# Row vectors spread by a stream shuffle, the scores as four 64x64 tiles, and the conv products moved ahead on GpSimd

## The chip, the cores and the metric

One Trainium2 chip, all 8 of its cores. Each core runs the same program on its own 64 of the 512 tokens, with its own copy of every weight to read from HBM and no word to the others. The metric is the device time of the slowest core, in microseconds (us), median of several executions.

## What is computed

One layer of a decoder trunk on 512 tokens of width 1024, all in float32. Cut to what matters:

```python
h = rms_norm(x, pre_mix_g)
q, k, v, u_pool, u_conv, g_logits = split(h @ w_in)        # 512, 512, 512, 256, 512, 3072 columns
attn = softmax(q k^T / 8 + bias(distance) + causal mask) @ v      # 8 heads of 64
pool = (trailing mean of u_pool over 2/4/8/16 tokens - u_pool) @ w_group * scale
conv = silu(layer_norm(depthwise_conv31(a * sigmoid(gt)) + b_dw))  # 256 channels
gates = sigmoid(g_logits + b_gate)
merged = gates[0] * (attn @ w_attn_o) + gates[1] * (pool @ w_pool_o) + gates[2] * (conv @ w_conv_o)
x = x + rms_norm(merged @ w_out, post_mix_g)
x = x + rms_norm((silu(gt) * up) @ w_ffn_out, post_ffn_g)  # gt, up = rms_norm(x) @ w_ffn_in, 2816 wide
```

## The kernel before

**The stream of weights.** Apart from K and V, all weights reach a core as 61 chunks (`STREAM`), mostly of 1 MB: 2 for q, 2 for conv, 1 for pool, 4 each for the pool, conv and attention gates, 4 for the branch projections, 4 for `w_out`, 24 for the two FFN input matrices in three units (the last 8 of 768 KB), 10 `down` and two `down_end` of 512 KB. They go through a ring of 15 slots in SBUF. SyncE (SP) issues them in this order, each as soon as `chunk_used` says that its slot is free; TensorE (PE) waits for `ring_full` of a slot, multiplies, and raises `chunk_used`.

**A unit on TensorE.** The 64 tokens of a core fill half the columns of the array, so `halves` (L667) puts the left half of a unit's output columns in partitions 0 to 63 of a PSUM bank and the right half in 64 to 127, with two matmuls of 64 weight columns that run side by side. A float32 matmul is two instructions in the trace, so a 1 MB chunk of 2 k-tiles is 8 MATMULs. `near_unit` (L765) does the same for 96 tokens (own 64 and 32 before them) without halving.

**Order.** All five engines run an order written out by hand, with semaphores. After K and V (until 55 us in the profile) TensorE does: q, conv, transposes of q, the pad row, pool, transposes, scores, gate_pool, transposes of the probabilities, the pool groups, the mean over conv channels, gate_conv, the variance, attention times V, gate_attn, branches, `out`, FFN, down.

**Row vectors.** The gate biases, the two post-norm gains and the causal pad row are vectors along the free dimension that every partition needs. GpSimd (POOL) loads them at L322 as single rows `rows`; TensorE multiplies each by a row of ones: the pad row at L804 into bank 7, and through `row_halves` (L780) a pair for each of the three gate units (it opens the accumulation that the unit ends) and for the two gains, which ScalarE copies to `gain_mix` and `gain_ffn`.

**Scores.** VectorE (DVE) copies q into `q_bd`, block diagonal for two heads; L822 multiplies it by `kT`, one 128x128 by 128x512 matmul for each of 4 pairs. VectorE takes the row maxima (L569), ScalarE the exponentials, VectorE scales (L577). Attention times V (L856) is, for each pair and each 128 keys, a 128x128 by 128x128 matmul of which the two diagonal 64x64 blocks are used.

**The conv products.** `conv_taps` (L243) multiplies 31 shifted windows with their taps, 128x1984 elements for each of two halves of the channels. VectorE makes one half after the maxima and ahead of L577; GpSimd makes the other after the window sums of the pool branch (L326 to L336), and not before all scores are there. VectorE then sums both (L581), adds the bias (L584), and TensorE takes the mean over channels (L841), for which it waits for `y_made`.

Of the kernel before, what the change touches and what calls it, by code (L numbers as in the profile page):

```python
# [27 lines left out]
P = 128  # L28
# [36 lines left out]
R_GATE, R_MIX, R_FFN, R_PAD = 0, 6, 8, 10  # L65


# [9 lines left out]

SLOTS = 15
# [4 lines left out]
def build(nc, x_keys, w_k, w_v, stream, rows_in, vecs, pool_share, rel_bias, onehot_in, w_pool_g, out):  # L83
# [40 lines left out]
    rows = at("rows", A + 35, [3, 512])  # L124
    q_bd = at("q_bd", A + 70, [PAIRS, P])
    gain_mix = at("gain_mix", A + 74.75, [HALF])
# [5 lines left out]
    x_tok = at("x_tok", A + 41, [HALF])  # L132
# [15 lines left out]
    taps = [at("taps_0", A + 43, [OWN, CONV_K]), at("taps_1", A + 8, [OWN, CONV_K])]  # L148
# [25 lines left out]
    with ExitStack() as ctx:  # L174
        bank = [ctx.enter_context(nc.psum_tensor(f"bank{i}", [P, 512], F32)) for i in range(8)]

        def sem(name):
# [7 lines left out]
        rows_full, vecs_full, table_full, onehot_full, share_full, x_turned, pool_w_full = (  # L185
            sem("rows_full"), sem("vecs_full"), sem("table_full"), sem("onehot_full"), sem("share_full"),
# [5 lines left out]
        pool_step, ones_made, consts_made, table_one, q_bd_zeroed = (  # L192
            sem("pool_step"), sem("ones_made"), sem("consts_made"), sem("table_one"), sem("q_bd_zeroed"))

        near_made, near_read = sem("near_made"), sem("near_read")
        pad_full, far_made, gain_full, gain_spread = sem("pad_full"), sem("far_made"), sem("gain_full"), sem("gain_spread")
# [8 lines left out]
        q_moved, q_turned, q_bd_made = sem("q_moved"), sem("q_turned"), sem("q_bd_made")  # L205
        conv_moved, conv_turned, conv_sig_made = sem("conv_moved"), sem("conv_turned"), sem("conv_sig_made")
        pool_moved, pool_turned, u_pool_made = sem("pool_moved"), sem("pool_turned"), sem("u_pool_made")
        gate_made = sem("gate_made")
# [73 lines left out]
        def _(pool):  # L282
# [33 lines left out]
            pool.memset(q_bd[:, :, :], 0.0).then_inc(q_bd_zeroed, 1)  # L316
# [37 lines left out]
        def _(act):  # L354
# [48 lines left out]
            act.wait_ge(pad_full, 1)  # L403
            for p in range(PAIRS):
                act.activation(bias[:, p, NEAR_KEYS:], bank[7][:, NEAR_KEYS:], ACT.Identity,
                               bias=bias[:, p, NEAR_KEYS - 1:NEAR_KEYS]).then_inc(far_made, 1)
# [15 lines left out]
            def gate_tanh(name, i, b):  # L422

                act.wait_ge(chunk_used, AFTER[name])
                act.activation(gate[:, i, :], bank[b][:, :], ACT.Tanh, scale=0.5).then_inc(gate_made, 1)  # L425

            gate_tanh("gate_pool", 1, 1)
# [9 lines left out]
            gate_tanh("gate_conv", 2, 2)  # L437
            for i, b in enumerate(ATTN_BANK):
                act.wait_ge(attn_full, i + 1)
                heads = bank[b][:, :].rearrange("p (a c) -> p a c", a=PAIRS)  # L440
                for h in range(2):
                    r = slice(64 * h, 64 * h + 64)
                    act.activation(attnT[r, 2 * i:2 * i + 2, :], heads[r, 2 * i:2 * i + 2, r], ACT.Copy).then_inc(attnT_made, 1)
# [7 lines left out]
            gate_tanh("gate_attn", 0, 3)  # L451

            act.wait_ge(gain_full, 1)
            act.activation(gain_mix[:, :], bank[5][:, :], ACT.Copy).then_inc(gain_spread, 1)
# [9 lines left out]
            act.wait_ge(gain_full, 2)  # L464
            act.activation(gain_ffn[:, :], bank[3][:, :], ACT.Copy).then_inc(gain_spread, 1)
# [602 lines left out]
```

## Time and profile before

| | us |
|---|---|
| timed, median of 3 | 221.62 (221.44 to 222.16) |
| the profiled execution's own time | 219.48 |
| its span on the slowest core (core 3) | 217.6 |
| spans of the 8 cores | 215.9 to 217.6 |
| TensorE busy in the span | 205.1 (94%) |
| VectorE / ScalarE / GpSimd busy | 58.8 / 46.7 / 28.1 |
| read from HBM per core | 67.74 MB, 312 GB/s over the span |

"Busy" counts an engine's instructions, not its waits. The DMA line gives the mean busy share of a core's 16 DMA engines in 40 slices of the span; a chunk is split over all 16 and has landed when the last of them is done. The granted clock is a share of 2.4 GHz, TensorE's upper level; 0.50 is its lower level, 1.2 GHz.

### The profile page before, as it was taken

What the parts mean: (1) busy time and instruction counts of PE and PEld (TensorE: products, weight loads), DVE (VectorE), ACT (ScalarE), POOL (GpSimd) and SP (SyncE); (2) the same over time, 40 slices, a digit from 0 to 9 for tenths busy, and PEclk for the clock granted to TensorE, in tenths of its full rate; (3) what the DMA queues carried; (4) which work ended last, traced back from release to release, by engine and by line L of the source; (5) the groups of instructions that cost most, each with busy time, mean ns of one, the idle gap of its engine ahead of it and who ended that gap; (6) DMA issues with size and microseconds to landing.
All of it is one profiled execution on the core that took longest, in us unless ns stands there. A gap on an engine that the chain in (4) does not pass through costs nothing.

```text
span 217.6 us, 2170 instructions; the slowest of 8 cores (215.9 to 217.6 us)
## 1 busy us (share of the span) xinstructions
PE 205.1 (94%) x863; PEld 100.5 (46%) x863; DVE 58.8 (27%) x112; ACT 46.7 (21%) x93; POOL 28.1 (13%) x43
## 2 busy tenths in 40 slices
PE   7799999999999997599999998999999999999991
PEld 7578888678635434226533232233233244333320
DVE  0479642570003599500101410401011011100003
ACT  3679243210604511401301021201001011100001
POOL 7000793100300570001000000101000000000001
PEclk9999999999999999679888888678888888888886
DMA  5999999999899999999999999999999999999701
GB/s 133 277 314 349 352 337 349 340 328 319 280 320 355 328 343 324 342 349 346 351 331 346 348 339 339 333 336 334 355 346 314 332 356 339 345 339 340 252 17 48
DMA packets 12870, 68.15 MB, mean 313 GB/s; under 512 B 1747, under 2 KB 2748, under 8 KB 6076
## 3 DMA queue, kind: packets, MB, share of 16 engines
q1 hardware_dynamic: 12224, 67.78, 92.6%
q0 software_dynamic: 256, 0.09, 0.4%
q10 hardware_dynamic: 380, 0.14, 0.3%
q8 instruction: 7, 0.11, 0.2%
q14 instruction: 3, 0.02, 0.1%
HBM read 67.74 MB, written 0.27 MB: 312 GB/s over the span
## 4 chain that ended last, share of the span: by engine, by line
PE 55%; issue 30%; DVE 9%; DMA 2%; POOL 1%; ACT 1%; POOLq 0%; DVEq 0%; SPq 0%
PE bank L667 22%; PE bank L765 5%; PE bank L707 4%; PE bank L710 4%; PE bank L713 3%; PE bank L697 3%; PE bank L698 3%; PE bank L699 3%; DVE taps L243 3%; DMA kv_raw<-in_w_k_dram 2%; PE bank L856 2%; DVE y_conv L581 2%; PE bank L822 2%; PE bank L780 1%; DVE prob L577 1%
## 5 line engine op out<-in xcount | busy, mean ns | idle before, releaser
L667 PE MATMUL bank<-ring,xT 128*64 128x512 f32 (+1 forms) x192 | 48.2, 672 | 0.2 <-DVE xT L635 0.2
L667 PEld LDWEIGHTS bank<-ring,xT 128*64 128x64 f32 x192 | 16.2, 160 | 29.8 <-issue 29.8
L667 PE MATMUL bank<-ring,h_own 128*64 128x512 f32 (+1 forms) x128 | 27.8, 592 | 0.0
L667 PE MATMUL bank<-ring,ffT 128*64 128x512 f32 x88 | 23.6, 701 | 0.0
L667 PEld LDWEIGHTS bank<-ring,h_own 128*64 128x64 f32 x128 | 9.5, 147 | 18.8 <-issue 17.8
L508 DVE TENSOR_TENSOR kv_lo<-kv_raw,kv_hi 128x512 fp32r<-128x512 f32 x16 | 13.3, 837 | 17.0 <-ACT kv_hi L368 16.8
L667 PEld LDWEIGHTS bank<-ring,ffT 128*64 128x64 f32 x88 | 7.0, 156 | 14.8 <-issue 14.8
L368 ACT ACTIVATE kv_hi<-kv_raw 128x512 fp32r<-128x512 f32 x16 | 10.0, 628 | 15.9 <-PE bank L699 6.8
L697 PE MATMUL bank<-kv_hi,x_hi 128*128 128x512 f32 x32 | 13.1, 409 | 0.0
L699 PE MATMUL bank<-kv_hi,x_lo 128*128 128x512 f32 x32 | 12.5, 390 | 0.0
L698 PE MATMUL bank<-kv_lo,x_hi 128*128 128x512 f32 x32 | 12.5, 390 | 0.0
L707 PE MATMUL bank<-x_hi,kv_hi 128*128 128x512 f32 x32 | 9.7, 428 | 1.3 <-ACT kv_hi L368 1.3
L765 PE MATMUL bank<-ring,h_own 128*96 128x512 f32 (+1 forms) x32 | 10.8, 490 | 0.0
L710 PE MATMUL bank<-x_hi,kv_lo 128*128 128x512 f32 x32 | 9.2, 412 | 0.0
L314 POOL TENSOR_TENSOR ss<-ss,sq 128x512 f32<-128x512 f32 x6 | 9.1, 1512 | 0.5
L473 ACT ACTIVATE ff_tanh<-bank,stat 128x512 f32<-128x512 f32 (+1 forms) x3 | 2.0, 652 | 32.0 <-PE bank L667 20.8
L351 POOL TENSOR_TENSOR stat<-stat 128x1 f32<-128x1 f32 x1 | 0.6, 568 | 63.6 <-DVE stat L619 63.6
L667 PE MATMUL bank<-ring,mixT 128*64 128x512 f32 x32 | 8.6, 702 | 0.0
L713 PE MATMUL bank<-x_lo,kv_hi 128*128 128x512 f32 x32 | 8.6, 390 | 0.0
L707 PEld LDWEIGHTS bank<-x_hi,kv_hi 128*128 128x128 f32 x32 | 6.3, 204 | 3.2 <-issue 2.0
L765 PEld LDWEIGHTS bank<-ring,h_own 128*96 128x96 f32 x32 | 5.1, 163 | 5.6 <-issue 4.9
L425 ACT ACTIVATE gate<-bank 128x512 f32<-128x512 f32 x3 | 1.8, 598 | 26.4 <-PE bank L667 26.4
(158 smaller groups left out, 202.8 us busy)
## 6 DMA issues: line engine op xcount, KB each, us to landing
ring<-in_down_dram SPq DMA_DIRECT2D x10, 1024.0 KB, 21.7
ring<-in_ff_gate_dram SPq DMA_DIRECT2D x8, 1024.0 KB, 15.2
ring<-in_ff_up_dram SPq DMA_DIRECT2D x8, 1024.0 KB, 14.5
ring<-in_gate_pool_dram SPq DMA_DIRECT2D x4, 1024.0 KB, 31.6
ring<-in_gate_conv_dram SPq DMA_DIRECT2D x4, 1024.0 KB, 30.7
ring<-in_gate_attn_dram SPq DMA_DIRECT2D x4, 1024.0 KB, 22.0
ring<-in_branch_dram SPq DMA_DIRECT2D x4, 1024.0 KB, 21.1
ring<-in_out_dram SPq DMA_DIRECT2D x4, 1024.0 KB, 18.2
```

What stands on the lines that cost most here:

```text
L243: return engine.tensor_tensor(taps[c][:, :, :], windows, w, ALU.mult)
L314: pool.tensor_tensor(ss[:, :], ss[:, :], sq[:, k, :], ALU.add).then_inc(sq_added, 1)
L368: act.activation(kv_hi[:, i % KV_STAGE, :], kv_raw[:, i, :], ACT.Copy).then_inc(w_hi_made, 1)
L508: dve.tensor_tensor(kv_lo[:, i, :], kv_raw[:, i, :], kv_hi[:, i % KV_STAGE, :].bitcast(F32), ALU.subtract)\
L667: ins = pe.matmul(dst[64 * h:64 * h + 64, 0:n], lhsT, w[:, h * n:(h + 1) * n], start=start, stop=stop)
L697: pe.matmul(dst, a_hi, b_hi, start=start, stop=False)
L698: pe.matmul(dst, a_hi, b_lo, start=False, stop=False)
L699: return pe.matmul(dst, a_lo, b_hi, start=False, stop=stop)
L707: pe.matmul(bank[p][:, :], w_hi[p], x_hi[:, k, :], start=k == 0, stop=False)
L710: pe.matmul(bank[p][:, :], kv_lo[:, k, p * P:(p + 1) * P], x_hi[:, k, :], start=False, stop=False)
L713: ins = pe.matmul(bank[p][:, :], w_hi[p], x_lo[:, k, 0:SEQ], start=False, stop=k == KT - 1)
L765: ins = pe.matmul(dst[0:NEAR_TOK, 0:n], near[k], w[:, i, :], start=k == 0, stop=k == KT - 1)
```

## The change

Four things, of which none alters a weight or the stream.

1. **Rows.** `rows` and all matmuls with rows of ones go (L804, L780 five times). The host hands each row four times; GpSimd clears a tile and writes the row to partitions 0, 32, 64 and 96 with four DMAs, and VectorE spreads it over its 32 partitions in place with a stream shuffle: the pad row at the start, the gate biases into `gate` before the copy of q, the two gains after the attention gate. The biases are now added by VectorE (`gate_sum`), which then stands between TensorE and ScalarE's tanh.
2. **Scores.** q stays dense (`qT`), and each pair of heads takes two matmuls of 64 rows by 64 columns at two places of the array, into two banks: eight 64x64 by 64x512 matmuls in place of four. Heads are kept in the order `SCORE_HEADS`.
3. **Attention times V** takes only the needed blocks: 32 matmuls of 64 weight columns and 64 moving columns in place of 16 of 128 and 128. It is split around the variance.
4. **Order.** GpSimd makes its conv products first, then the window sums; gate_conv goes ahead of the mean over conv channels; the row of conv scales (`conv_row_full`) goes into the middle of gate_attn.

```diff
@@ gpsimd
             link(pool.memset(pool_w[:, :, :], 0.0))
+            link(pool.memset(pad_mask[:, :], 0.0))
+            for r in range(4):
+                pool.dma_start(pad_mask[32 * r:32 * r + 1, :], pad_in[r:r + 1]).then_inc(pad_full, 16)
...
             pool.wait_ge(kv_step, 2 * KT)
+            link(pool.memset(gate[:, :, :], 0.0))
             for r in range(4):
-                pool.dma_start(rows[32 * r:32 * r + 1, :, :], rows_in[r:r + 1]).then_inc(rows_full, 16)
+                pool.dma_start(gate[32 * r:32 * r + 1, :, :], gate_rows_in[r:r + 1]).then_inc(gate_rows_full, 16)
+
+            pool.wait_ge(conv_u_made, 1)
+            conv_taps(pool, 0).then_inc(taps_made, 1)
...
-            pool.wait_ge(conv_u_made, 1)
-            pool.wait_ge(score_full, PAIRS)
-            conv_taps(pool, 0).then_inc(taps_made, 1)
+            pool.wait_ge(taps_summed, 2)
+            for i, gain in enumerate((gain_mix, gain_ffn)):
+                link(pool.memset(gain[:, :], 0.0))
+                for r in range(4):
+                    pool.dma_start(gain[32 * r:32 * r + 1, :], gain_rows_in[r:r + 1, i]).then_inc(gain_rows_full, 16)
             pool.wait_ge(ms_conv_made, 1)
@@ vector
+            def spread(t, full, n, made):
+
+                dve.wait_ge(full, n)
+                dve.stream_shuffle(t, t, [0] * 32).then_inc(made, 1)
+
+            spread(pad_mask[:, :], pad_full, 64, pad_spread)
+            for i in range(3):
+                spread(gate[:, i, :], gate_rows_full, 64, gate_spread)
+
             dve.wait_ge(q_turned, 1)
...
+            dve.tensor_copy(qT[:, :, :].rearrange("p a t -> p (a t)"), bank[3][:, 0:256]).then_inc(qT_made, 1)
...
+            def gate_sum(name, i, b):
+
+                dve.wait_ge(chunk_used, AFTER[name])
+                dve.tensor_tensor(gate[:, i, :], bank[b][:, :], gate[:, i, :], ALU.add).then_inc(gate_summed, 1)
+
+            dve.wait_ge(gate_spread, 3)
+            gate_sum("gate_pool", 1, 1)
+            gate_sum("gate_conv", 2, 2)
             dve.wait_ge(mean_full, 1)
...
+            gate_sum("gate_attn", 0, 3)
+            for i, gain in enumerate((gain_mix, gain_ffn)):
+                spread(gain[:, :], gain_rows_full, 128, gain_spread)
             dve.wait_ge(y_tanh_made, 1)
@@ tensor
-            one, values = row_of(R_PAD)
-            pe.matmul(bank[7][:, :], one, values, start=True, stop=True).then_inc(pad_full, 1)
...
-                pe.matmul(bank[4 + p][:, :], q_bd[:, p, :], kT[:, p, :], start=True, stop=True).then_inc(score_full, 1)
-
-            gate_unit("gate_pool", bank[1], R_GATE + 2)
+            for g in range(2):
+
+                for odd in range(2):
+                    r = slice(64 * odd, 64 * odd + 64)
+                    for half in range(2):
+                        p = 2 * g + half
+                        ins = pe.matmul(bank[4 + 2 * g + odd][64 * half:64 * half + 64, :], qT[r, QT_PLACE[p], :], kT[r, p, :],
+                                        start=True, stop=True)
+                    ins.then_inc(score_full, 1)
+
+            unit("gate_pool", bank[1], HALF, own)
...
-            row_halves(bank[5], R_MIX, True).then_inc(gain_full, 1)
...
-            row_halves(bank[3], R_FFN, True).then_inc(gain_full, 1)
```

TensorE, between the pool groups and the start of attention times V. Before (the `rows` pair is the bias of the conv gate; `y_conv` is the conv output):

```order
190 L836 MATMUL bank<-d_pool,pool_w 128x64 [waits conv_u_made,pool_w_full,d_made]
191 L836 MATMUL bank<-d_pool,pool_w 128x64
192 L841 MATMUL bank<-y_conv,mean_w 128x64 [waits poolT_made,y_made]
193 L841 MATMUL bank<-y_conv,mean_w 128x64
194 L780 MATMUL bank<-rows,ones 64x512 [waits u_pool_made]
195 L780 MATMUL bank<-rows,ones 64x512
196 L667 MATMUL bank<-ring,h_own 64x512 [waits ring_full9]
197 L667 MATMUL bank<-ring,h_own 64x512 x3
```

And now, at the same place:

```order
187 L833 MATMUL bank<-d_pool,pool_w 128x64 [waits conv_u_made,pool_w_full,d_made]
188 L833 MATMUL bank<-d_pool,pool_w 128x64
189 L686 MATMUL bank<-ring,h_own 64x512 [waits ring_full9,u_pool_made]
...
196 L686 MATMUL bank<-ring,h_own 64x512 x3
197 L856 MATMUL bank<-y_conv,mean_w 128x64 [waits poolT_made,y_made]
198 L856 MATMUL bank<-y_conv,mean_w 128x64
199 L847 MATMUL bank<-probT,v_tok 64x64 [waits probT_made]
200 L847 MATMUL bank<-probT,v_tok 64x64 x15
```

The wait for `y_made` has moved behind the four chunks of the conv gate, and the bias pair is gone.

GpSimd, from the row of scales of K and V on, as it is now (before, `taps` stood behind the seven instructions of the window sums, and `rows` where `gate` is loaded):

```order
20 L322 TENSOR_TENSOR stat<-stat 128x4
21 L324 MEMSET gate 128x1536
22 L326 DMA gate<-in_gate_rows_dram 1x16x96 x4
23 L244 TENSOR_TENSOR taps_99<-u_conv,vec 128x1984
24 L333 TENSOR_TENSOR sum_a<-u_pool 128x2x95
...
30 L343 TENSOR_TENSOR d_pool<-d_pool,u_pool 128x128
31 L347 MEMSET gain_mix 128x512
32 L349 DMA gain_mix<-in_gain_rows_dram 1x16x32 x4
33 L347 MEMSET gain_ffn 128x512
34 L349 DMA gain_ffn<-in_gain_rows_dram 1x16x32 x4
35 L351 TENSOR_TENSOR stat<-stat 64x1
```

The reciprocal root for the conv norm (L351) now stands behind two clears and eight DMAs.

## Rows read from the trace of the kernel before

**Rows 1.** The page: span; DMA share in 40 slices; GpSimd's DMA queue (packets, MB, share).

```profile
span 217.6 us, 2170 instructions; the slowest of 8 cores (215.9 to 217.6 us)
DMA  5999999999899999999999999999999999999701
q0 software_dynamic: 256, 0.09, 0.4%
```

**Rows 2.** Spans and mean granted clock by core.

```profile
core 2: 217.4 us, clock 0.870
core 6: 216.1 us, clock 0.879
```

**Rows 3.** Timeline of PE on core 3: start, us, what, count, idle before.

```profile
46.28 1.09 PE L750 MATMUL bank<-ident,h_own 128*64 128x128 f32 x16
...
66.55 1.12 PE L804 MATMUL bank<-rows,ones 1*128 1x512 f32 x2
71.98 3.63 PE L822 MATMUL bank<-kT,q_bd 128*128 128x512 f32 x8
76.54 7.09 PE L667 MATMUL bank<-ring,h_own 128*64 128x512 f32 x32
89.38 1.10 PE L841 MATMUL bank<-y_conv,mean_w 128*128 128x64 f32 x4 [3.46 <-DVE y_conv L584]
90.41 1.97 PE L780 MATMUL bank<-rows,ones 1*64 1x512 f32 x4
92.31 8.42 PE L667 MATMUL bank<-ring,h_own 128*64 128x512 f32 x32
100.83 4.54 PE L856 MATMUL bank<-probT,v_tok 128*128 128x128 f32 x32
105.71 1.28 PE L780 MATMUL bank<-rows,ones 1*64 1x512 f32 x4
...
188.34 8.63 PE L667 MATMUL bank<-ring,ffT 128*64 128x512 f32 x32
```

**Rows 4.** Timeline of DVE and POOL on core 3: the conv products, the row DMAs.

```profile
56.05 2.02 POOL L322 DMA_DIRECT2D rows<-in_rows_dram  x4 [14.54 <-PE bank L699]
76.06 4.08 POOL L243 TENSOR_TENSOR taps<-u_conv,vec 128x1984 f32<-128x1984 f32 x1
76.26 5.96 DVE L243 TENSOR_TENSOR taps<-u_conv,vec 128x1984 f32<-128x1984 f32 x1
```

**Rows 5.** Stretches of core 3: busy PE, PEld, DVE, ACT, POOL, clock, DMA share, GB/s.

```profile
88.20:95.00 6.80, 5.62 (x16) 2.06 (x18) 1.65 (x5) 1.03 (x4) 0.00 (x0) 0.50 1.01 352
142.80:212.40 69.60, 69.58 (x283) 23.25 (x279) 4.19 (x7) 3.64 (x6) 0.95 (x3) 0.81 0.90 307
```

**Rows 6.** SP's ring DMA at L274, core 3: the first down chunk, issue and landing.

```profile
L274 SPq DMA_DIRECT2D ring<-in_down_dram x1: 327/327/327, 161.7 to 161.7; - x1
DMA to landing us min/median/max: 17.4/17.4/17.4
```

**Rows 7.** The same on core 3, the last 1 MB chunk.

```profile
L274 SPq DMA_DIRECT2D ring<-in_down_dram x1: 328/328/328, 179.9 to 179.9; - x1
DMA to landing us min/median/max: 26.7/26.7/26.7
```

**Rows 8.** The same on core 2, the last 1 MB chunk.

```profile
L274 SPq DMA_DIRECT2D ring<-in_down_dram x1: 327/327/327, 179.7 to 179.7; - x1
DMA to landing us min/median/max: 28.1/28.1/28.1
```

**Rows 9.** The same on core 6, the last 1 MB chunk.

```profile
L274 SPq DMA_DIRECT2D ring<-in_down_dram x1: 327/327/327, 177.4 to 177.4; - x1
DMA to landing us min/median/max: 28.9/28.9/28.9
```

**Rows 10.** Timeline of core 6: that chunk's first weight load, and ScalarE behind the last matmul.

```profile
206.35 0.22 PEld L667 LDWEIGHTS bank<-ring,ffT 128*64 128x64 f32 x4 [1.10 <-DMA ring<-in_down_dram]
210.82 0.60 ACT L490 ACTIVATE junk<-bank 128x512 f32<-128x512 f32 x1 [15.25 <-PE bank L667]
```

More of the change, by code:

```diff
@@ L76 @@
     AFTER[_name] = _c + 1
+SCORE_HEADS = [0, 2, 1, 3, 4, 6, 5, 7]
+QT_PLACE = [0, 2, 1, 3]
 SLOTS = 15
@@ L769, in near_unit @@
                 return ins
-            def row_of(row):
-                at_ = 32 * (row % 4)
-                return ones[at_:at_ + 1, 0:P], rows[at_:at_ + 1, row // 4, :]
-            def row_halves(dst, row, stop):
-                for h in range(2):
-                    one, values = row_of(row + h)
-                    ins = pe.matmul(dst[64 * h:64 * h + 64, :], one[:, 0:64], values, start=True, stop=stop)
-                return ins
-            def gate_unit(name, dst, row):
-                row_halves(dst, row, False)
-                c, k = FIRST[name], 0
-                while k < KT:
-                    w = chunk(c)
-                    for i in range(w.shape[1]):
-                        ins = halves(dst, HALF, own[k], w[:, i, :], False, k == KT - 1)
-                        k += 1
-                    ins.then_inc(chunk_used, 1)
-                    c += 1
             unit("q", bank[3], 256, own)
@@ L837, in _, with attention @@
                     .then_inc(pool_y_full, 1)
+            pe.wait_ge(u_pool_made, 1)
+            unit("gate_conv", bank[2], HALF, own)
+            def attention(i):
+                pe.wait_ge(probT_made, 2 * i + 2)
+                for p in (2 * i, 2 * i + 1):
+                    for k in range(4):
+                        for odd in range(2):
+                            head = 2 * p + odd
+                            place = SCORE_HEADS.index(head)
+                            ins = pe.matmul(bank[ATTN_BANK[i]][64 * odd:64 * odd + 64, p * OWN:(p + 1) * OWN],
+                                            v_tok[:, k, head * HEAD:(head + 1) * HEAD],
+                                            probT[:, k, place // 2, 64 * (place % 2):64 * (place % 2) + 64],
+                                            start=k == 0, stop=k == 3)
+                ins.then_inc(attn_full, 1)
             pe.wait_ge(y_made, 2)
@@ L842, in _ @@
             ins.then_inc(mean_full, 1)
-            pe.wait_ge(u_pool_made, 1)
-            gate_unit("gate_conv", bank[2], R_GATE + 4)
+            pe.wait_ge(probT_made, PAIRS)
+            attention(0)
             pe.wait_ge(y_sq_made, 1)
@@ L849, in _ @@
             ins.then_inc(var_full, 1)
-            def attention(b, pairs):
-                for p in pairs:
-                    pe.wait_ge(probT_made, p + 1)
-                    for k in range(4):
-                        ins = pe.matmul(bank[b][:, p * P:(p + 1) * P], v_tok[:, k, p * P:(p + 1) * P], probT[:, k, p, :],
-                                        start=k == 0, stop=k == 3)
-                ins.then_inc(attn_full, 1)
-            pe.wait_ge(probT_made, PAIRS)
-            attention(ATTN_BANK[0], (0, 1))
-            attention(ATTN_BANK[1], (2, 3))
-            pe.wait_ge(conv_diag_made, 1)
-            pe.matmul(bank[0][:, 320:320 + OWN], ones[0:OWN, :], diag[0:OWN, 0, 0:OWN], start=True, stop=True)\
-                .then_inc(conv_row_full, 1)
-            pe.wait_ge(q_bd_made, 2)
-            gate_unit("gate_attn", bank[3], R_GATE)
+            attention(1)
+            c = FIRST["gate_attn"]
+            for k in range(KT):
+                if k % 2 == 0:
+                    w = chunk(c + k // 2)
+                if k == 4:
+                    pe.wait_ge(conv_diag_made, 1)
+                    pe.matmul(bank[0][:, 320:320 + OWN], ones[0:OWN, :], diag[0:OWN, 0, 0:OWN], start=True, stop=True)\
+                        .then_inc(conv_row_full, 1)
+                ins = halves(bank[3], HALF, own[k], w[:, k % 2, :], k == 0, k == KT - 1)
+                if k % 2:
+                    ins.then_inc(chunk_used, 1)
             b0 = FIRST["branch"]
@@ L947, in _ @@
             ff_unit(0)
-            pe.wait_ge(gain_spread, 2)
             ff_unit(1)
```

89 lines of the change are left out of this document (37 added, 52 removed).

## The prediction, made before the changed kernel ran

> **What bounds the kernel now.** I read the page's slices first, then the spans of the cores, then what happens to the last chunks. The page shows two resources that look full: TensorE is busy in 94% of the span, and the DMA line is at 9 from the second slice to the 37th [rows 1]. Both can't set the end, so the question is who waits for whom where the stream ends.
>
> The stream: on core 3 the last 1 MB chunk is issued at 179.9 and lands 26.7 later, at 206.6 [rows 7]. 26.7 us is nearly nine chunks' time, so it stood in a queue: a chunk that is issued earlier waits longer and lands no earlier. Core 6 shows just that. It issued the same chunk at 177.4, 2.5 us ahead of core 3, and got it after 28.9 us, at 206.3 [rows 9]. Its TensorE was then waiting for it (idle 1.10, ended by the ring's DMA), loaded the first weights at 206.35, and ScalarE took over at 210.82, 4.5 us later; 5.3 us more end the span at 216.1 [rows 2, 10]. So core 6 is bound by its stream, by the rule: landing of the last 1 MB chunk plus 9.8 us.
>
> The other cores by that rule: core 3 would end at 206.6 + 9.8 = 216.4 and ended at 217.6, so 1.2 us of its TensorE work can go before the stream binds it. On core 2 the chunk is issued at 179.7 and lands 28.1 later, at 207.8 [rows 8]; the rule gives 217.6, and its span is 217.4 [rows 2]. Core 2 is on its stream already. **What the slowest core can gain from TensorE in this execution is 217.6 - 217.4 = 0.2 us**, whatever the change saves.
>
> **What the change does on TensorE, part by part (core 3).**
>
> Pad row: 1.1 goes, at L804 [rows 3]. The three bias pairs of the gate units: L780 takes 1.28 in its last place and 1.97 at the slow clock; with the first at 1.28 too, 4.5 go. The two gain pairs stood ahead of waits for VectorE and give nothing.
>
> Scores: 3.63 for eight MATMULs of 512 columns [rows 3]. Now sixteen, four at a time on four parts of the array. If the four run side by side, half the time, 1.8; if only the column halves do, as in `halves`, the same 3.6, gain 0. I take 1.8: the gates' pairs already run two at a time (32 MATMULs in 7.09, 0.44 for two).
>
> The wait for `y_made`: TensorE idles 3.46 ahead of the channel mean, and the granted clock is 0.50, the 1.2 GHz level, from 88.2 to 95.0 [rows 3, 5]. Gate_conv, 7.1 us at full clock, is now in that place. VectorE delivers earlier too: its product takes 5.96 from 76.26, of which GpSimd is at its own until 80.14; behind that it needs 2.1 [rows 3, 4]. With GpSimd's product moved ahead, beside the maxima, VectorE should need about 2.1 from the same point. So the wait goes, 3.5, and gate_conv runs at full clock, 8.42 - 7.09 = 1.3.
>
> By the Trainium skill (SBUF — State Buffer, "SBUF: two separate sides") VectorE with two inputs in SBUF and GpSimd take their shared port for whole instructions, and the other blocks; the overlap above agrees (5.96 = 3.88 + 2.08). By it the maxima, which read PSUM, don't suffer; were the 5.96 the product's own time, y would come 3.9 us later and gate_conv would still cover it.
>
> Attention times V: 32 MATMULs in 4.54; now 64. Nearest rows: L750 has 16 with 64 weight columns and 128 moving ones in 1.09, 68 ns each at clock 1.00, so 4.4, and 5.4 at the 0.81 of that stretch; at L856's own 142 ns each it would be 9.1 [rows 3]. I take 5.4 (its form is nearer): 0.9 lost, at most 4.6.
>
> New waits. The gate rows are now issued behind a clear of 1536 elements on GpSimd, at most 3.2 us by its 4.08 for 1984 [rows 4]; before, the rows were there at 66.55. Latest 69.8, plus three shuffles. A shuffle is not in the trace: 512 elements at VectorE's rate above are 0.54, at the blocked rate 1.5. At 0.54 the copy of q is done near 71.8 against scores at 70.9: 0 to 0.9 lost, to 3.8 with 1.5 each; q, the bias and the conv input queue behind. Later, `convT` stands behind the third gate sum and two shuffles, 1.9 us, and TensorE has the pool branch chunk, 2.1, as cover; with 1.5 each 2.9 would be lost. Eight row DMAs at 0.5 each (2.02 for four [rows 4]) and two clears hold GpSimd some 6 us from about 86; the reciprocal root queues behind them, and is wanted in the middle of gate_attn, past 95. Nothing lost.
>
> Sum: 1.1 + 4.5 + 1.8 + 3.5 + 1.3 - 0.9 = **11.3 us less on TensorE before the branches**; with every low end (scores 0, clock 0, attention -4.6, waits -3.8 and -2.9) it is about -2, but all of them at once are unlikely; 2 or 3 may be missing.
>
> **What is late next.** TensorE starts `down` at 188.34 [rows 3]; 11.3 earlier is 177.0. The first down chunk lands at 161.7 + 17.4 = 179.1 on core 3 [rows 6] and the tenth at 206.6, one in 3.06 us; TensorE needs 8.63 / 4 = 2.2 for one. So from 179 on it starves, waits 0.9 us for each chunk, and ends by the rule above. The saving is bought back almost whole as waits for the ring.
>
> Span after: core 2 stays at 217.4, core 3 falls to 216.4. How late a core's last landing is the change doesn't set; another execution may have its latest core anywhere from 216.1 to 217.4. I take 217.0. The change adds DMA packets: eight row DMAs become twenty counting `pool_w`'s four in both; the eight made 256 packets and 0.4% of the span on each engine, 0.9 us [rows 1], so twelve more cost up to 1.3, and as low as 0 since the pieces are tiny and other engines may be late. I take 0.2. 217.2 is 0.4 below 217.6; the profiled time 219.48 becomes 219.1, and the median, 2.1 above it, **221.2**.
>
> **The rivals.**
>
> *The stream is less late.* If the latest core looks like core 3 or 6 (216.1 to 216.4), and the clock, 0.81 through the last 70 us at 100% busy [rows 5], rises to 1.00 once TensorE works 70% of the time, which takes 0.9 off the last 4.5: spans 215.2 to 216.4, times 219.2 to 220.4. Against it: core 6 waited and its mean clock is only 0.879. 0.25.
>
> *The stream moves with TensorE.* If an earlier issue did land earlier, all 11.3 would count: 210.3. Core 6 against core 3 speaks against it. 0.03.
>
> *Starved, the clock falls (slower).* The place is the last chunk. If the granted clock is at 0.50 there, 4.5 us become 4.5 x 0.81 / 0.50 = 7.3, and core 2 ends at 220.2: 224.2. It decides as soon as a stretch of 0.50 reaches past 207 on the latest core. For it: the 0.50 of rows 5 followed an idle 3.46. Against: gaps of 0.9 are shorter, and a slow chunk (3.5) fills its 3.06. 0.07. By the Trainium skill (TensorE: Matmul & The Clock Gate, "Why this matters for your kernels") waits for DMA between bursts of matmuls let the clock drop; core 6's idle 1.10 at the end shows no such drop.
>
> *The added packets cost their share (slower).* 12 more DMAs at 0.9 us per eight put 1.3 us on the latest engine: 217.4 + 1.3 = 218.7, time 222.7. It decides if the latest engine is among those that write the rows. For: the queue's 0.4%. Against: half of its packets are 4 bytes, and the other half up to eight times larger than the new ones. 0.08.
>
> *It doesn't do what it says* (scores not side by side, waits as above): the saving falls to 3 or 5, still above the 1.2 that reach the stream: the forecast's time.
>
> **How the numbers follow.** Forecast (stream binds, 220.9 to 221.9) 0.57, less late 0.25, moves 0.03, clock 0.07, packets 0.08. A measurement tells 0.3%, 0.66 us, from no change. Faster than 220.96: the second and third and a little of the first, 0.32. Slower than 222.28: the last two, 0.14. Same: 0.54. Range 219.8 to 222.7 leaves out some 0.15.
>
> **What would show it.** Right: in the profile after, `down` starts before 180; the weight loads of `down` wait for the ring's DMA; the last 1 MB chunk is issued near 169 and still lands at 206 to 208; the idle 3.46 and the 0.50 stretch at 88 are gone. Wrong: landings before 205, which would say that the queue was not what held them; or a `down` that starts at 185 and no ring waits, which would say that VectorE's new work took the saving.

## The result, and the profile after

| | median, us | lowest to highest | executions |
|---|---|---|---|
| before, first comparison | 222.01 | 220.67 to 224.37 | 12 |
| after | 222.38 | 221.55 to 223.30 | 12 |

Ratio 1.004, 95% interval 1.0022 to 1.0058: 0.4% slower. I had forecast 221.2, no change with a lean to faster. The time lies inside the range (219.8 to 222.7), but on the other side of the kernel before. On three other chips the same kernel came out at 0.988, 0.982 and 0.9925, 0.8 to 1.8% faster; both facts have to be explained. (Medians, here and in the next section, include executions in which one die ran slower than the other, most of them of the kernel before; the ratios leave those out.)

The profiled execution took 221.94 us. The page after, against [rows 1], and the spans and clocks, against [rows 2]:

```profile
span 220.1 us, 2233 instructions; the slowest of 8 cores (217.8 to 220.1 us)
PEclk9999999999999999888888768888888886888886
DMA  6999999999999999999999999999999999999811
q0 software_dynamic: 640, 0.12, 0.4%
```

```profile
core 0: 220.1 us, clock 0.873
...
core 3: 219.2 us, clock 0.876
...
core 5: 219.5 us, clock 0.989
```

TensorE fell from 94% to 90% busy while the span grew by 2.5 us, and GpSimd's queue has 640 packets instead of 256, at the same 0.4%. Core 5, at a clock of 0.989, ends no earlier than core 3 at 0.876: TensorE's speed does not set these ends.

TensorE on core 3, in the columns of [rows 3] (start, us, what, count, idle before):

```profile
69.77 1.95 PE L817 MATMUL bank<-kT,qT 64*64 64x512 f32 x16
71.65 7.09 PE L686 MATMUL bank<-ring,h_own 128*64 128x512 f32 x32
...
81.15 7.60 PE L686 MATMUL bank<-ring,h_own 128*64 128x512 f32 x32
88.68 0.76 PE L856 MATMUL bank<-y_conv,mean_w 128*128 128x64 f32 x4
89.37 1.30 PE L847 MATMUL bank<-probT,v_tok 128*64 128x64 f32 x32
...
90.71 1.21 PE L847 MATMUL bank<-probT,v_tok 128*64 128x64 f32 x30
...
96.54 4.43 PE L686 MATMUL bank<-ring,h_own 128*64 128x512 f32 x16
100.79 2.28 PE L686 MATMUL bank<-ring,poolT 128*64 128x512 f32 x8
```

In the trace of before the same pool branch stood on core 3 at

```profile
115.37 2.28 PE L667 MATMUL bank<-ring,poolT 128*64 128x512 f32 x8
```

so TensorE reaches the branches 14.6 us earlier. The start of the h_own pass moved by 1.1 (46.28 in [rows 3], 45.20 after); 13.5 are the change's. The sixteen scores take 1.95 where eight took 3.63. Gate_conv stands where the idle 3.46 was and runs without a wait, in 7.60 where it took 8.42. Attention times V is 64 MATMULs in some 2.6 us where 32 took 4.54.

VectorE and GpSimd on core 3, against [rows 4]; GpSimd's first line is four row DMAs at the start, which the kernel before doesn't have:

```profile
66.00 0.72 DVE L555 STREAM_SHUFFLE gate<-gate 128x512 f32<-128x512 f32 x1
...
73.46 3.19 DVE L244 TENSOR_TENSOR taps<-u_conv,vec 128x1984 f32<-128x1984 f32 x1
```

```profile
4.07 2.20 POOL L307 DMA_DIRECT2D pad_mask<-in_pad_dram  x4 [0.31 <-POOL pad_mask L305]
...
70.46 4.11 POOL L244 TENSOR_TENSOR taps<-u_conv,vec 128x1984 f32<-128x1984 f32 x1 [12.06 <-DVE u_conv L571]
```

A shuffle costs 0.72. VectorE's product takes 3.19 instead of 5.96: GpSimd's ends at 74.57, and 2.08 later VectorE's is done, at 76.65.

Stretches of core 3, against [rows 5], in the same columns:

```profile
82.00:95.00 13.00, 13.00 (x116) 6.47 (x114) 4.05 (x9) 3.57 (x9) 5.52 (x11) 0.87 0.99 324
142.80:212.40 69.60, 57.41 (x225) 16.75 (x223) 3.35 (x5) 2.95 (x5) 0.00 (x0) 0.81 0.93 319
```

The 0.50 at 88 to 95 is gone, and in the last 70 us TensorE works 57.4 us where it worked 69.6. The rest is waiting for weights: the costliest-groups part of the page has for `down`

```profile
L686 PE MATMUL bank<-ring,ffT 128*64 128x512 f32 x88 | 26.3, 740 | 6.6 <-DMA ring<-in_down_dram 6.6
```

and the last two full chunks on core 3, against [rows 7], are issued and used like this (SP's ring DMAs; then PE's timeline):

```profile
L275 SPq DMA_DIRECT2D ring<-in_down_dram x2: 2232/2402/2572, 173.2 to 175.8; - x2
DMA to landing us min/median/max: 33.6/33.6/33.6
```

```profile
206.90 2.33 PE L686 MATMUL bank<-ring,ffT 128*64 128x512 f32 x8 [0.72 <-DMA ring<-in_down_dram]
209.46 4.43 PE L686 MATMUL bank<-ring,ffT 128*64 128x512 f32 x16 [0.23 <-DMA ring<-in_down_dram]
```

The last of the two is issued 4.1 us earlier than before (175.8, not 179.9) and lands 2.8 us later, at 175.8 + 33.6 = 209.4. The end, 219.2, is 9.8 us behind it: the rule of the prediction holds to the tenth, and the stream itself is late. It is late all along: as a mean over the cores, the seventh chunk's last piece lands at 49.2 (48.2 in the trace of before), the 25th at 109.4 (106.7), the 61st and last at 212.4 (208.7). The change's first four DMAs issue at 4.1 us, so these landings alone don't say whether the change makes them late. Other executions of the same kernel do: in e5, e10 and e15, below, the seventh chunk lands at 47.7 to 48.2.

### The profile page after: what moved, and what is told of

It reads as the page before. It is cut to its first block, busy times and chain, and to the rows that moved or that the text cites. A ratio compares the mean times of both kernels' runs of the same rounds, so it can differ in the third digit from the quotient of the medians.

```text
span 220.1 us, 2233 instructions; the slowest of 8 cores (217.8 to 220.1 us)
## 1 busy us (share of the span) xinstructions
PE 198.0 (90%) x881; PEld 94.7 (43%) x881; DVE 61.6 (28%) x126; ACT 45.2 (21%) x89; POOL 39.2 (18%) x58
## 4 chain that ended last, share of the span: by engine, by line
PE 54%; issue 37%; DVE 3%; DMA 2%; POOL 1%; ACT 1%; POOLq 0%; DVEq 0%; SPq 0%
PE bank L686 24%; PE bank L784 5%; PE bank L726 4%; PE bank L729 4%; PE bank L732 3%; PE bank L716 3%; PE bank L717 3%; PE bank L718 3%; DMA kv_raw<-in_w_k_dram 2%; PE bank L847 1%; PE bank L826 1%; PE bank L817 1%; PE bank L761 1%; POOL stat L322 0%; PE bank L769 0%
## 5 line engine op out<-in xcount | busy, mean ns | idle before, releaser
L686 PE MATMUL bank<-ring,xT 128*64 128x512 f32 (+1 forms) x192 | 50.1, 676 | 4.5 <-DMA ring<-in_ff_up_dram 2.9
L686 PE MATMUL bank<-ring,ffT 128*64 128x512 f32 x88 | 26.3, 740 | 6.6 <-DMA ring<-in_down_dram 6.6
L686 PEld LDWEIGHTS bank<-ring,xT 128*64 128x64 f32 x192 | 15.3, 158 | 36.9 <-issue 25.1
L511 DVE TENSOR_TENSOR kv_lo<-kv_raw,kv_hi 128x512 fp32r<-128x512 f32 x16 | 13.9, 880 | 16.2 <-ACT kv_hi L377 15.9
L686 PEld LDWEIGHTS bank<-ring,h_own 128*64 128x64 f32 x128 | 9.6, 143 | 14.6 <-issue 13.4
L668 DVE SCALAR_TENSOR_TENSOR ff<-ff_silu,stat,bank 128x512 f32<-128x512 f32 (+1 forms) x3 | 2.1, 703 | 22.3 <-PE bank L686 22.3
L482 ACT ACTIVATE ffT<-bank 128x512 f32<-128x512 f32 (+1 forms) x3 | 1.7, 562 | 31.3 <-PE bank L934 31.3
(167 smaller groups left out, 207.8 us busy)
```

The source lines that it names most:

```text
L511: dve.tensor_tensor(kv_lo[:, i, :], kv_raw[:, i, :], kv_hi[:, i % KV_STAGE, :].bitcast(F32), ALU.subtract)\
L686: ins = pe.matmul(dst[64 * h:64 * h + 64, 0:n], lhsT, w[:, h * n:(h + 1) * n], start=start, stop=stop)
```

## The experiments

All were timed in five rounds beside the kernel before. "Last landing" is the time at which the last chunk of the ring stream has landed, as a mean over the eight cores of the profiled execution. The runs of one chip stand together; between chips only ratios compare.

| chip | kernel | median, us | ratio (interval) | last landing |
|---|---|---|---|---|
| 1 | e1_reorder | 219.43 | 0.9934 (0.9912 to 0.9956) | 209.4 |
| 1 | e2_no_rows | 218.84 | 0.9941 (0.9918 to 0.9964) | 209.1 |
| 1 | e3_rows_twice | 220.55 | 1.0012 (0.9992 to 1.0032) | 211.1 |
| 1 | e4_shallow | 220.41 | 0.9979 (0.9955 to 1.0003) | 210.4 |
| 2 | e5_after_again | 218.36 | 0.9881 (0.985 to 0.9912) | 209.1 |
| 2 | e6_one_dma | 218.54 | 0.9887 (0.9845 to 0.993) | 208.8 |
| 2 | e7_before_12 | 221.28 | 0.9966 (0.9923 to 1.0009) | not compared |
| 2 | e8_act_queue | 217.75 | 0.9857 (0.9827 to 0.9886) | 208.6 |
| 3 | e9_before_again | 221.86 | 0.9968 (0.9933 to 1.0003) | 209.9 |
| 3 | e10_after_third | 218.18 | 0.9821 (0.9779 to 0.9862) | 208.9 |
| 3 | e11_no_rows_again | 218.03 | 0.9806 (0.9774 to 0.9839) | 208.4 |
| 3 | e12_act_one | 218.03 | 0.98 (0.9761 to 0.9838) | 208.3 |
| 4 | e13_after_less | 217.48 | 0.9865 (0.9844 to 0.9887) | 207.9 |
| 4 | e14_before_less | 220.96 | 1.0003 (0.9972 to 1.0033) | 208.1 |
| 4 | e15_after_fourth | 218.66 | 0.9925 (0.9903 to 0.9948) | 208.9 |
| 4 | e16_before_third | 220.98 | 0.9968 (0.9918 to 1.0017) | 208.7 |
| 5 | e17_after_more | 221.75 | 1.0035 (1.0007 to 1.0063) | 212.2 |
| 5 | e18_before_more | 225.74 | 1.0054 (1.0003 to 1.0104) | 211.9 |

The two theories at the start: the end is the stream's (S), and TensorE's gain is worth only what lies above it; or the change pays for its own DMAs with a late stream (P).

**One part of the gain, and the gain without the DMAs.** e1 is the kernel before with TensorE's order alone changed: gate_conv ahead of the channel mean, the variance between the halves of attention times V.

```
 # e1_reorder, in before's TensorE program
-            pe.wait_ge(y_made, 2)
-            pe.wait_ge(poolT_made, 2)
-            ... channel mean into bank[0] ...
             ... gate_conv ...
+            pe.wait_ge(y_made, 2)
+            pe.wait_ge(poolT_made, 2)
+            ... channel mean into bank[0] ...
```

> The kernel before with one edit: the four conv-gate chunks go ahead of the channel mean, and the variance between the two halves of attention times V; no row vector, DMA or matmul is changed. Theory S (the weight stream sets the end, by its last landings): TensorE loses the 3.46 us wait and the slow stretch and is some 5 us ahead at the branches, the last 1 MB chunk is issued some 5 us earlier, and the time stays within 0.3% of before, ratio 0.997 to 1.001. Rival T (TensorE sets the end): 3.5 to 5 us faster, ratio 0.977 to 0.985. Rival Q (chunks issued earlier than the stream can take them slow it down): slower than before, as the full change is, ratio 1.003 to 1.006.

e2 is the changed kernel with its row DMAs taken out; e3 issues each of them twice, the second into the next partition:

```
 # e2_no_rows                                   (the same for gate and the gains)
-            for r in range(4):
-                pool.dma_start(pad_mask[32 * r:32 * r + 1, :], pad_in[r:r + 1]).then_inc(pad_full, 16)
 # e3_rows_twice
+                for d in range(2):
+                    pool.dma_start(pad_mask[32 * r + d:32 * r + d + 1, :], pad_in[r:r + 1])...
```

> The changed kernel without the sixteen row DMAs of GpSimd: the tiles are cleared and spread as before, so pad mask, gate biases and gains are zero. Theory P (the added small DMAs delay the stream): the last landings come 1 us or more earlier than in the changed kernel, and the time is 0.3 to 0.8% below it, at or under before: ratio 0.995 to 1.000. Rival Q (deeper queue) or V (the later stream in the one profiled execution was chance): no difference to the changed kernel, ratio to before 1.003 to 1.005 under Q.

> The changed kernel with every row DMA of GpSimd issued twice, the second into the next partition, 32 in place of 16; the result is the same. Theory P: another 0.4% over the changed kernel, ratio to before 1.007 to 1.010, and the last landings 1 us or more later. Rivals Q and V: as the changed kernel, 1.003 to 1.005.

```
 # e4_shallow, SP's wait ahead of a ring DMA
-                    sp.wait_ge(chunk_used, c - SLOTS + 1)
+                    sp.wait_ge(chunk_used, c - SLOTS + 5)
```

> The changed kernel, but SyncE issues a ring chunk from the sixteenth on only when four more chunks have been used than its slot needs, so that at most eleven chunks are outstanding. Rival Q: the stream is as fast as before again, last landings 2 to 3 us earlier than in the changed kernel, ratio to before 0.997 to 1.001. Theories P and V: no gain, ratio 1.003 to 1.006, or more where the queue runs empty.

e1, with a part of TensorE's gain and no new DMA, and e2, with all of it and none of the row DMAs, gain the same 0.6 to 0.7%: behind the first part of the gain nothing more is to be had. For e1 this is between what S and its rival T had forecast, which suggests that the kernel before is not on its stream in every execution. The row DMAs do cost: 32 instead of none, 0.7% or 1.7 us on this chip, with the last landing 2.0 us later. That is 0.05 us each, so 16 would cost 0.85. A ring that is four chunks shallower (e4) lands at 210.4, between e2 and e3, so no earlier. The changed kernel itself wasn't timed on this chip; e4's 0.9979, and the middle of e2 and e3, put it at some 0.998. Its gain here is small or none.

**The same kernel on another chip, and other ways to issue the rows.**

> The changed kernel itself, for comparison on the same chip as its neighbours. Its first comparison gave ratio 1.004; theory P (each row DMA of GpSimd costs the stream some 0.07 to 0.1 us) wants 0.998 to 1.004 and last landings 1 us or more behind a kernel without these DMAs.

```
 # e6_one_dma
-            for r in range(4):
-                pool.dma_start(pad_mask[32 * r:32 * r + 1, :], pad_in[r:r + 1]).then_inc(pad_full, 16)
+            pool.dma_start(pad_mask[::32, :], pad_in).then_inc(pad_full, 16)
```

> The changed kernel with one row DMA per tile in place of four: the four copies of a row go to partitions 0, 32, 64 and 96 in one DMA, so 4 in place of 16, the same bytes and result. Theory P (the number of DMAs is what costs): last landings as without row DMAs, ratio to before 0.993 to 0.996, 0.5% under the changed kernel. Rival B (the bytes or their small pieces cost, not the number of DMAs): as the changed kernel.

```
 # e7_before_12, in before's GpSimd program
+            for r in range(4):
+                pool.dma_start(spare[32 * r:32 * r + 1, :], rows_in[r:r + 1, 0]).then_inc(spare_full, 16)
 ... and eight more behind the taps
```

> The kernel before with twelve added row DMAs of GpSimd into a spare tile that nobody reads, four at the start and eight behind its conv products, as the change has them. Theory P: the stream's last landings move back about 1 us; since TensorE is 0 to 1 us behind the stream in the kernel before, the time rises by 0.1 to 0.5%. Rival V (only chance moved the stream): ratio 0.998 to 1.002 and landings as before.

```
 # e8_act_queue: the memset signals, ScalarE issues
-                pool.dma_start(pad_mask[32 * r:32 * r + 1, :], pad_in[r:r + 1]).then_inc(pad_full, 16)
+                        act.wait_ge(cleared, 1)
+                        act.dma_start(pad_mask[32 * r:32 * r + 1, :], pad_in[r:r + 1]).then_inc(pad_full, 16)
```

> The changed kernel with its sixteen row DMAs issued by ScalarE in its hardware queue in place of GpSimd. Theory P in the form that any extra DMA costs the engines a stop: as the changed kernel, 0.998 to 1.004. Rival W (GpSimd's software path costs, not the DMA): as without row DMAs, 0.993 to 0.996.

Unchanged, the kernel is now 1.2% faster than before. A quarter of the row DMAs (e6) changes nothing that can be seen, ScalarE's hardware queue (e8) takes off 0.6 us, and twelve more in the kernel before (e7) can't be seen. With 1.7 us for 32 DMAs, P can't carry the 3.7 us by which the first trace was late.

**Both kernels on one chip, with traces.** e9 is the kernel before, e10 the changed one, e11 repeats e2, e12 joins e6 and e8.

> The kernel before itself, for a trace of it on the same chip as the next three. If the first comparison went against the change because that chip's stream of weights ran late (theory S), the stream of this kernel lands here where it lands in the changed one, within 1 us at chunks 24 and 60, and its cores end at different distances behind it: cores at a granted clock near 0.87 over 3 us behind their last landing, since TensorE sets their end, others about 2 us behind. If the changed kernel's own DMAs make its stream late (theory P), this kernel's last landing is 1.5 to 3 us earlier than the changed kernel's (which was 211.5 to 213.1 against 207.4 to 210.2 in the first traces). The ratio is 1.000 in either case.

> The changed kernel once more, beside the kernel before and the same without its row DMAs. Theory S: ratio 0.985 to 0.995 wherever the stream is not late; theory P: 1.000 to 1.006, with last landings about 2 us behind those of the kernel before. The first comparison gave 1.004, the second chip's 0.988 with last landings of 209.1 us as a mean.

> The changed kernel without its 16 row DMAs (tiles stay zero), now beside the changed kernel on one chip. Theory P: 1.5 to 3 us faster than the changed kernel, the whole of what the first trace was late by. Theory S: at most 0.7 us faster, since 32 such DMAs in place of none cost 1.7 us on the first experiments' chip and so 16 some 0.85.

> The changed kernel with one DMA for each row tile in place of four, issued by ScalarE's hardware queue and not by GpSimd's software queue: 4 DMAs of 16 rows' data in all. On the second chip the queue alone gave 0.6 us and the number alone nothing. If what is left of the cost is per DMA, this comes out at the kernel without row DMAs (within 0.3 us); if the software queue is what costs, too, since it is not used; if the rows' DMAs cost nothing on any queue, all three of the changed kernels agree within 0.3 us. TensorE's part cannot show in any of them, as it waits for the ring: the ends differ only by the last landings.

The last landings of e9 and e10 are 0.9 us apart as a mean, the changed kernel's the earlier. With and without row DMAs 0.15 us lie between the medians, 0.5 between the landings. P has fallen as the main cause. What I had not expected is in the cores of e9 (e9's rows, then e10's):

```profile
core 5: 214.1 us, clock 0.914
core 6: 217.6 us, clock 0.856
core 7: 219.6 us, clock 0.855
```

```profile
core 5: 214.8 us, clock 0.902
core 6: 215.8 us, clock 0.858
core 7: 215.0 us, clock 0.870
```

Before, the end follows the clock; after, it doesn't. Core 7's stretch from 102 to 142 says how (busy PE, PEld, DVE, ACT, POOL, clock, DMA share, GB/s), e9 first, with four of its 40 us by themselves, and e10 second:

```profile
102.00:142.00 40.00, 38.52 (x180) 15.32 (x176) 7.25 (x18) 6.52 (x17) 1.12 (x2) 0.88 0.96 314
114.00:118.00 4.00, 4.00 (x22) 1.38 (x20) 0.00 (x0) 0.00 (x0) 0.00 (x0) 1.00 0.65 231
```

```profile
102.00:142.00 40.00, 36.02 (x145) 12.21 (x141) 8.67 (x22) 4.17 (x11) 0.55 (x1) 0.86 1.00 338
```

In the kernel before this core's TensorE frees slots so late that the queue runs down. The shortest time from issue to landing of any chunk behind the twentieth is 5.9 us on this core in e9, about two chunks' worth; from 114 to 118 the DMA engines are busy 65% of the time while TensorE has no pause. In e10 the shortest is 11.5 us. The stream doesn't get back what it loses there: the 25th chunk lands at 105.9 in e9 and 106.3 in e10, the 27th at 114.3 and 112.2, the last at 212.8 and 208.6. This is read from traces; no run changed the depth on this core alone.

**One chunk less.** Two chunks are loaded by half, in either kernel:

```
+                part = kk * width // (2 if c in (36, 38) else 1)
-                sp.dma_start(ring[:, slot, 0:kk * width], stream[name][i]).then_inc(ring_full[slot], 16)
+                sp.dma_start(ring[:, slot, 0:part], stream[name][i][:, 0:part]).then_inc(ring_full[slot], 16)
```

> The changed kernel with two of its 1 MB weight chunks (numbers 36 and 38) loaded by half, so 1 MB less in the stream and the same instructions on every engine (the other half of each slot keeps what an earlier chunk left, so the output is another). If the stream sets the changed kernel's end in every core, it ends earlier by the time of one chunk at this rate: chunks 24 to 36 landed in 37.7 us in the trace of before, 3.1 us each, so 2.5 to 3.1 us earlier than the changed kernel on the same chip. If TensorE set the end, nothing.

> The same cut of 1 MB in the kernel before. If TensorE sets its end in the cores with a granted clock near 0.86 and these are the slowest, the whole gains under 0.7 us, though the stream is 3.1 us shorter. If the stream sets it as in the changed kernel, 2.5 to 3.1 us.

> The changed kernel, to stand beside the two cuts on one chip. Where the stream is as fast as on the last two chips (last landings near 209 us) the ratio is 0.980 to 0.990; where it is as late as in the first comparison (211.5 to 213.1), 1.000 to 1.005, and then the cores of the kernel before that are not held by TensorE end as late as those of the changed one.

> The kernel before, for a trace of it on this chip: last landings within 1 us of the changed kernel's if the stream's lateness is the chip's, 2 to 4 us earlier if it is the changed kernel's own. Ratio 1.000.

The changed kernel gains 1.2 us (218.66 to 217.48), less than the 2.5 I expected, with the last landing 1.0 us earlier. At the 40th chunk the lead was 1.9 us (152.1 against 154.0); why it shrinks wasn't tested. The kernel before gains nothing, 1.0003. Its cores in e14:

```profile
core 1: 219.0 us, clock 0.863
core 2: 213.5 us, clock 0.969
core 3: 213.3 us, clock 0.975
...
core 7: 219.1 us, clock 0.854
```

Core 1 is bound by TensorE. Its last full chunk and the one behind it, and TensorE at the end:

```profile
L275 SPq DMA_DIRECT2D ring<-in_down_dram x1: 343/343/343, 181.3 to 181.3; - x1
L275 SPq DMA_DIRECT2D ring<-in_down_end_dram x1: 328/328/328, 182.8 to 182.8; - x1
DMA to landing us min/median/max: 22.2/22.4/22.6
```

```profile
202.55 11.21 PE L668 MATMUL bank<-ring,ffT 128*64 128x512 f32 x42
```

These weights are there by 203.8 and 205.1, and TensorE is at work without a gap to 213.76. Cores 2 and 3, at a clock of 0.97, end 5.5 us earlier: the stream sets their end, and TensorE that of core 1. The distance from a core's last landing to its end sorts the cores: 6.3 to 7.5 us where it waited for the last weights (the low end at a clock of 1.00, the high one at 0.81 or with 0.50 in it), 7.8 to 12.7 where TensorE was behind. In four profiles of the changed kernel (the first, e5, e10, e15) all 32 cores are of the first kind. It isn't so in every one of its variants: e6's cores 6 and 7, at a granted clock of 0.81 throughout, end 8.2 and 9.9 behind their last landing, and that execution took 221.09. In the kernel before, the slowest cores are of the second kind (e14's 1, at 12.7; core 3 in the trace of before, at 8.0) or have had a queue that ran down (e9's 7, e14's 6 and 7: 4.9 and 6.1 us at the least, last landings 211.7 and 212.8 where the other six had 206.3 to 207.0).

One execution of e16 had all eight cores at 0.96 to 0.98. It took 217.4 us, less than any of the changed kernel's 18 executions in e5, e10 and e15 (217.74 to 219.46).

**One chunk more.** A full chunk is loaded to a tile that nothing reads, in either kernel:

```
                 sp.dma_start(ring[:, slot, 0:kk * width], stream[name][i]).then_inc(ring_full[slot], 16)
+                if c == 48:
+                    sp.dma_start(spare[:, :], stream["down"][0]).then_inc(spare_full, 16)
```

> The changed kernel with a 1 MB load more in the stream, to a tile that nothing reads, issued behind chunk 48: it lands ahead of all down weights and so makes the last landing later. It stands for a slower stream, as in the first comparison. If the stream sets every core's end: later by the time of a chunk, 2.5 to 3.1 us over the changed kernel of the other chips (218.2 to 218.7), so 220.9 to 221.7, and its last landings near 212, as in the first trace of the changed kernel. The 1 MB less gave 1.2 us, with the last landings 1.0 us earlier and the earlier ones 2.5: the end of the queue hides a part, so 1.2 us is the lower bound here, 219.5.

> The same 1 MB more in the kernel before. The stream and TensorE stand 1 to 3 us apart in it, so a stream that is 3 us later takes over: 0.5 to 2 us slower than the kernel before, which lost nothing when the stream was 1 MB shorter. The ratio of the two kernels with 1 MB more should then come near 1.00, against 0.98 to 0.99 without it: that would show that a late stream alone turns the gain into none. If the ratio stays at 0.99 or below, the late stream does not account for the first comparison.

e17 takes 221.75 us, 3.1 to 3.6 above the changed kernel elsewhere, with the last landings at 212.2: the picture of the first comparison, and the ratio to the plain kernel before, 1.0035, is near the 1.004 found there. Its cores:

```profile
core 0: 219.0 us, clock 0.866
...
core 7: 219.4 us, clock 0.904
```

e18's ratio is 1.0054, so the two kernels with the chunk more stand at 1.0035 / 1.0054 = 0.998, give or take some 0.6% by their intervals, where the two plain ones stood at 0.98 to 0.9925: the gain is gone. A stream that lands 3 us later is enough for that.

## Why the prediction missed, point by point

**TensorE: 11.3 us less.** Measured 13.5. Rows and scores came as taken (the scores 1.95 instead of half of 3.63). The wait ahead of gate_conv went, and of the 1.3 for its clock 0.8 came (7.60 for 8.42). Mis-sized was attention times V: 5.4 was taken for 64 MATMULs, nearest to L750's 68 ns each, and they took 2.6, 40 ns each; instead of 0.9 lost, 1.9 were gained. The shuffles at 0.72 lay between the two bounds, and neither path through them cost anything to speak of: the copy of q ended at 68.31 and the scores began at 69.77, behind TensorE's own transposes; `convT` was done at 103.16, 0.09 behind the end of the pool branch. One term of the low end doesn't add up: with 1.5 for each of two shuffles in place of 0.54 the 1.9 become 3.8, which is 1.7 beyond the cover of 2.1, not 2.9. The forecast and the range don't use it.

**Saving bought back as waits for the ring.** Right. TensorE waits 6.6 us for `down` alone, and from 156.7 on in the feed-forward chunks ahead of it too, where I had it wait from 179. The rule (last full landing plus 9.8) gave core 3's end exactly; core 5, at a clock of 1.00 there, needs 0.9 less, the 0.9 of the rival.

**The step that failed: "Span after: core 2 stays at 217.4 ... I take 217.0", with the median "2.1 above it".** Two things were taken as fixed that aren't.

First, the stream. I let the latest core's landing be 206 to 208 in any execution. In the first trace after, the full chunk landed at 209.0 to 210.6 on all cores, up to 2.8 us later than core 2's 207.8 [rows 8], and every core ended there: that gave 220.1 instead of 217.0, and 222.4 instead of 221.2. e17 shows that a stream late by that much gives the measured ratio and, within 0.6 us, the measured time. It was late in the whole comparison: the quickest of the twelve executions took 221.55, the longest of the eighteen in e5, e10 and e15 219.46. Why it was late there isn't settled, so the cause of this step stays open. The row DMAs can be a part: 0.2 to 0.9 us for the sixteen, by the medians of e10 against e11, e5 against e8, and half of e3 against e2; I had 0.2, with 1.3 as the bound. The rest, 2 us and more, was seen on no other chip. For a cause outside the kernel: the stream was 1.0 us late at the seventh chunk, where the same kernel with the same four early DMAs was not in e5, e10 and e15. The times of the kernel before don't decide: its 222.01 there is high, but on the third experiments' chip it took 222.38 beside a changed kernel of 218.18. Against a cause outside the kernel: the trace of before has its last landings at 208.7, but its 219.48 is not among the twelve times, so it may be from elsewhere. There is no trace of both kernels on the first comparison's chip.

Second, the 2.1 us between the profiled 219.48 and the median 221.62. I carried them over as a constant. What lies around a span is in the 219.48 already (1.8 to 2.1 us in every profiled execution); the 2.1 are cores of other executions that end later. On the experiments' chips the kernel before has its slowest core mostly at 218 to 220, at granted clocks of 0.85 to 0.88, where the profiled execution had 217.6. The gain of the change sits just there: it lifts cores whose TensorE is behind, or whose queue ran down, to the stream's own end, 214 to 217. On the fourth experiments' chip this gives 218.66 for 220.56. "What the slowest core can gain is 0.2 us" was true of one execution and was used for all.

**The rivals.** *The stream moves with TensorE*, at 0.03, is partly true: not where the queue is nine chunks' time deep, as on cores 3 and 6 in the trace of before, but where it had run down to 5.9 us, in e9's core 7, a TensorE that is ahead keeps the stream 4 us earlier. *The stream is less late* is what the other chips gave, 218.2 to 218.7, lower than its range of 219.2 to 220.4; its clock term came true on cores 4 to 7 of the first trace, which wait at a clock of 1.00 and end 8.9 behind the full chunk.

*Starved, the clock falls*, at 0.07, came true in part. In the first trace it didn't set an end: the slowest core, 0, fell to 0.50 behind a wait at 183, but was back at 0.81 for the last weights. Core 1 of e10, the slowest of its execution, waited at the place that the rival names, and fell there (PE's timeline; then a stretch, in the columns of [rows 5]):

```profile
203.84 7.07 PE L686 MATMUL bank<-ring,ffT 128*64 128x512 f32 x24 [2.17 <-DMA ring<-in_down_dram]
```

```profile
205.00:207.00 2.00, 2.00 (x8) 0.57 (x6) 0.00 (x0) 0.00 (x0) 0.00 (x0) 0.50 0.30 123
```

It ends 9.6 behind its last full chunk where its neighbours, cores 0 and 3, have 8.9; e5's core 0 shows the same with 9.7. So the rival's place was right and its price, 2.8, too high: 0.7 to 0.8. Waits as long don't always do it: core 6 of the first trace idles up to 2.09 and stays at 1.00. The Trainium skill (TensorE: Matmul & The Clock Gate, "Why this matters for your kernels") has waits between bursts lower the clock; e10's core 1 agrees, that core 6 doesn't.

*The added packets* cost less than their rival's 1.3: with 640 packets for 256 the queue's share of the engines' time stays at 0.4%.

**The signs.** `down` waits for the ring, and the idle 3.46 and the 0.50 stretch at 88 are gone, as said. "`down` starts before 180" failed in the first trace: it starts at 181.57 on core 3, 0.29 us of waiting behind, and at 180.8 to 183.1 on all cores, because its first chunk lands then; in e5 cores 0 to 5 start it at 177.8 to 179.7, cores 6 and 7 at 183.5 and 185.0. "Issued near 169" was wrong, 174 to 176: TensorE already waits in the feed-forward chunks, and so frees slots at the stream's pace. "Lands at 206 to 208" was wrong in the first comparison (209.0 to 210.6) and right, but for half a microsecond, in e5 (205.5 to 207.4).

## What to carry to other kernels

Where a stream and an engine end within 1% of each other, sort the cores of several executions by the distance from the last landing to the end before pricing anything: one execution may have no core of the kind that the change helps, and the difference between a profile and a median is not an overhead. Look also for the place where the queue is shallowest (the least time from issue to landing); in the traces of e9 and e14 an engine that was late there left the whole stream late, though the queue was deep again at the end. TensorE work saved beyond the stream was worth nothing here: e1, a reordering of a few lines, gained as much as the whole change without its DMAs on the same chip; and small row loads in a stream-bound kernel cost a little. A hardware queue may make them cheaper: e8 was 0.6 us under e5, though within their intervals, and e12 0.15 under e10.

## What was not expected of the hardware

- Sixteen scores MATMULs in four 64x64 parts of the array, 512 columns each in fp32, took 1.95 us at a granted clock of 1.00, against 3.63 for eight at 128x128; 64 of 64 weight columns by 64 moving ones took some 2.6, 40 ns each, at 0.81.
- The same kernel on the same data had its stream end at 208.9 to 209.1 us as a mean on three chips and at 212.4 in one trace on another. From the seventh to the last chunk, 54 chunks, it took 163.1 us there and 160.9 in e15.
- Copies of the kernel before came out at 0.9968 twice, with intervals to 1.0003 and 1.0017: of 0.3%, which I had called measurable, these comparisons can't be sure.
- The same kernel in the same execution is granted mean clocks from 0.844 to 1.000 (e15's cores 7 and 5), with spans of 215.1 and 215.3. Where the stream sets the end the clock hardly counts; where TensorE does, it was worth 5.5 us, down to the stream's own end (e14's cores 1 and 2).
- TensorE's clock can fall to its lower level during the last weights of a kernel whose mean clock looks high: e5's core 0, with a mean of 0.988, was at 0.50 from 205 to 207.5 and ended 0.8 later than it would have at 1.00.
